# Second block of a two-block transformer kernel: another order of its projection units around the attention heads

### What is the reference?

```python
def spatial_gating(u, v, w_s, b_s, g_v):
    v = layernorm(v, g_v)
    vc = v.reshape(bsz, seq // CHUNK, CHUNK, N_SGU_GROUPS, SGU_GROUP_DIM)   # CHUNK 128, 8 groups
    w = jnp.where(causal[None], w_s, jnp.zeros_like(w_s))
    mixed = jnp.einsum('gts,bcsgd->bctgd', w, vc) + b_s.T[None, None, :, :, None]
    return u * mixed.reshape(bsz, seq, SGU_WIDTH)

def second_block(x, ...):
    h = rmsnorm(x, mix_pre_g[l])
    proj = h @ w_in[l]                      # 1024 x 7176
    u, v_s, q, k, v_a, g_a, g_b, f_logit = jnp.split(proj, IN_SPLITS, axis=-1)
    y_a = spatial_gating(jax.nn.gelu(u), jax.nn.gelu(v_s), w_spatial[l], b_spatial[l], sgu_norm_g[l])
    y_b = forgetting_attention(q, k, v_a, f_logit, b_forget[l])   # 8 heads of 128, causal, with decay
    merged = jax.nn.sigmoid(g_a) * y_a + jax.nn.sigmoid(g_b) * y_b
    x = x + rmsnorm(merged @ w_out[l], mix_post_g[l])
    ...                                     # then a SwiGLU layer
```

### What does the change do?

The `su` units leave the place behind `sv` and become the fillers of the first four attention stages; `ga0` to `gb1` fill the next four stages and the two that only finish heads. `gb2` and `gb3` follow the attention. The `sgu` products move into stages five and six. The combination of the gates is cut into four parts of 256 columns, and the transposes wait for one part each. The row scale is spread behind sv1, and ScalarE splits sv2's slot before it waits for the diagonal. The layer norm of the spatial half is spread over the four `fk` units.

```diff
# order of the units (banks, weight loads and splits follow it)
-    for name, base2 in (("sv", 1024), ("su", 0)):
...
+    SOURCE = {"sv": 1024, "su": 0, "fq": 2048, "fk": 3072, "fv": 4096, "ga": 5120, "gb": 6144}
+    def block2_unit(name):
+        a = SOURCE[name[:2]] + int(name[2]) * 256
+        unit(name, 1, slot_cols(w2in, a, a + 256))
+    for j in range(4):
+        block2_unit(f"sv{j}")
+        if j == 1:
+            unit("scale_b", upper=True)
+    unit("wsT0"), unit("wsT1")
+    unit("sf", 1, slot_cols(w2in, 7168, 7176))
+    for name in ("fq", "fk", "fv"):
         for j in range(4):
-            unit(f"{name}{j}", 1, slot_cols(w2in, base2 + j * 256, base2 + (j + 1) * 256))
-            if name == "sv" and j == 0:
-                unit("scale_b", upper=True)
-        if name == "sv":
-            unit("wsT0"), unit("wsT1")
-    unit("sf", 1, slot_cols(w2in, 7168, 7176))
-    for name, base2 in (("fq", 2048), ("fk", 3072), ("fv", 4096)):
-        for j in range(4):
-            unit(f"{name}{j}", 1, slot_cols(w2in, base2 + j * 256, base2 + (j + 1) * 256))
+            block2_unit(f"{name}{j}")
             if name == "fq" and j == 0:
                 unit("sfT")
     unit("cc")
-    for j in range(4):
-        unit(f"sgu{j}")
-
-    GATE_UNITS = []
-    for name, base2 in (("ga", 5120), ("gb", 6144)):
-        for j in range(4):
-            GATE_UNITS.append(f"{name}{j}")
-            unit(f"{name}{j}", 1, slot_cols(w2in, base2 + j * 256, base2 + (j + 1) * 256))
+    FOX_FILL = ["su0", "su1", "su2", "su3", "ga0", "ga1", "ga2", "ga3", "gb0", "gb1"]
+    for n, name in enumerate(FOX_FILL):
+        block2_unit(name)
+        if n in (4, 5):
+            unit(f"sgu{2 * n - 8}"), unit(f"sgu{2 * n - 7}")
+    block2_unit("gb2"), block2_unit("gb3")
# TensorE
-        def to_fm(ready, value):
+        def to_fm(ready, value, step=0):
 
             e = fm_event[0]
             fm_event[0] += 1
-            pe.wait_ge(sem(ready), value)
             for j in range(4):
+                pe.wait_ge(sem(ready), value + j * step)
...
         for j in range(4):
             tm_unit(f"sv{j}", fm)
-            if j == 0:
+            if j == 1:
                 spread_scale("b")
...
-            tm_unit(f"su{j}", fm)
         fm_unit("sf", fm)
         for name in ("fq", "fk"):
...
+        def spatial_products(js):
+            pe.wait_ge(sem("vn_ready"), 1)
+            for j in js:
+                pe.wait_ge(*evacuated(f"wsT{j % 2}"))
+                begin(f"sgu{j}")
+                qt, half = j // 2, j % 2
+                for a in range(4):
+                    g = 4 * half + a
+                    ins = pe.matmul(bank_of(f"sgu{j}")[:, a * P:(a + 1) * P], wsT[:, g, :],
+                                    v_n[:, qt, g * P:(g + 1) * P], start=True, stop=True)
+                ins.then_inc(unit_done, 1)
         pe.wait_ge(*evacuated("cc"))
         for j in range(4):
             for name in ("fq", "fk", "fv"):
                 pe.wait_ge(*evacuated(f"{name}{j}"))
 
-        def gate_unit(j):
-            if j < len(GATE_UNITS):
-                tm_unit(GATE_UNITS[j], fm)
-
-        attention("fox", gate_unit)
-        to_fm("tm_ready", 3)
+        stage = STAGES["fox"]
+        for m, name in enumerate(FOX_FILL):
+            n = stage[0] + m
+            if n in stage:
+                scores(n)
+            tm_unit(name, fm)
+            if m in (4, 5):
+                spatial_products((2 * m - 8, 2 * m - 7))
+            if n - 1 in stage:
+                turn(n - 1)
+            if n - 2 in stage:
+                values(n - 2)
+        tm_unit("gb2", fm), tm_unit("gb3", fm)
+        to_fm("tm_ready", 3, 1)
# ScalarE
-        act.wait_ge(sem("diagonal_ready"), SCALES.index("b") + 1)
...
+        for j in range(4):
+            ahead(f"sv{j}")
+            if j == 0:
+                act.wait_ge(sem("diagonal_ready"), SCALES.index("b") + 1)
+            rows_out(f"sv{j}", part(v_n, j), ACT.Gelu_apprx_tanh)
...
+                if name == "fk" and j == 1:
+                    act.wait_ge(sem("lnvar_ready"), 1)
+                    act.activation(mv[:, 4:6], mv[:, 4:6], ACT.Sqrt).then_inc(tick(own, "lnstd_ready"), 1)
+        def block2_rows(name):
+            dst = {"su": u_g, "ga": sga, "gb": sgb}[name[:2]]
             ahead(name)
-            rows_out(name, part(dst, j % 4), ACT.Sigmoid)
-
-        attention("fox", gate)
+            rows_out(name, part(dst, int(name[2])), ACT.Gelu_apprx_tanh if name.startswith("su") else ACT.Sigmoid)
+        st = STAGES["fox"]
+        for m, name in enumerate(FOX_FILL):
+            n = st[0] + m
+            if n in st:
+                exps(n)
+            if n - 1 in st:
+                copy_pt(n - 1)
+            block2_rows(name)
+        block2_rows("gb2")
+        rows_out("gb3", part(sgb, 3), ACT.Sigmoid)
+        ahead("gb3")
# VectorE
             ahead(f"sv{j}")
-            if j == 0:
+            if j == 1:
                 scale_rows_ready("b")
             dve.wait_ge(*evacuated(f"sv{j}"))
...
+        def spatial_norm(part):
+            if part == 0:
+                for qt in range(QT):
+                    for a in range(2):
+                        dve.bn_stats(bnv[:, qt, a, :], v_n[:, qt, a * 512:(a + 1) * 512]).then_inc(tick(own), 1)
+            if part == 1:
+                for qt in range(QT):
+                    dve.bn_aggr(mvv[:, qt, :], bnv[:, qt].rearrange("p a s -> p (a s)")).then_inc(tick(own), 1)
+                dve.wait_ge(*last(own))
+                dve.tensor_scalar(mv[:, 4:6], mvv[:, :, 1], EPS, None, ALU.add).then_inc(tick(own, "lnvar_ready"), 1)
+            if part == 2:
+                dve.wait_ge(sem("lnstd_ready"), 1)
+                dve.reciprocal(mv[:, 4:6], mv[:, 4:6]).then_inc(tick(own), 1)
+                dve.wait_ge(*last(own))
+                for qt in range(QT):
+                    dve.tensor_scalar(v_n[:, qt, :], v_n[:, qt, :], mvv[:, qt, 0:1], mv[:, 4 + qt:5 + qt],
+                                      ALU.subtract, ALU.mult).then_inc(tick(own), 1)
+            if part == 3:
+                gsg = gains[:, GAIN["sgu_norm_g_2"], :].unsqueeze(1).to_broadcast((P, QT, D))
+                dve.tensor_tensor(v_n, v_n, gsg, ALU.mult).then_inc(tick(own, "vn_ready"), 1)
+            dve.wait_ge(*last(own))
...
             ahead(f"fk{j}")
             dve.wait_ge(*filled(f"fk{j}"))
             dve.tensor_tensor(k2[:, 2 * j:2 * j + 2, :], two(f"fk{j}"), scaled_pair(), ALU.mult).then_inc(freed(own, f"fk{j}"), 1)
+            spatial_norm(j)
...
-        attention("fox", lambda j: ahead(GATE_UNITS[j]))
-        for j in range(8):
-            dve.wait_ge(*evacuated(GATE_UNITS[j]))
-        dve.tensor_tensor(u_g, u_g, sga, ALU.mult).then_inc(tick(own), 1)
-        dve.tensor_tensor(tm, tm, sgb, ALU.mult).then_inc(tick(own), 1)
-        dve.wait_ge(*last(own))
-        dve.tensor_tensor(tm, tm, u_g, ALU.add).then_inc(tick(own, "tm_ready"), 1)
+        def spatial_gate(js):
+            for j in js:
+                dve.wait_ge(*filled(f"sgu{j}"))
+                qt, half = divmod(j, 2)
+                dve.wait_ge(*evacuated(f"su{2 * half}")), dve.wait_ge(*evacuated(f"su{2 * half + 1}"))
+                for a in range(4):
+                    g = 4 * half + a
+                    u = u_g[:, qt, g * P:(g + 1) * P]
+                    ins = dve.scalar_tensor_tensor(out=u, in0=bank_of(f"sgu{j}")[:, a * P:(a + 1) * P],
+                                                   scalar=vecs2[:, g:g + 1], in1=u, op0=ALU.add, op1=ALU.mult)
+                ins.then_inc(freed(own, f"sgu{j}"), 1)
+        def part(a, j):
+            return a[:, :, j * 256:(j + 1) * 256]
+        def gate_spatial(j):
+            dve.wait_ge(*evacuated(f"ga{j}"))
+            dve.wait_ge(*last(own))
+            dve.tensor_tensor(part(u_g, j), part(u_g, j), part(sga, j), ALU.mult).then_inc(tick(own), 1)
+        def combine(j):
+            dve.wait_ge(*evacuated(f"gb{j}"))
+            dve.wait_ge(*last(own))
+            dve.tensor_tensor(part(tm, j), part(tm, j), part(sgb, j), ALU.mult).then_inc(tick(own), 1)
+            dve.wait_ge(*last(own))
+            dve.tensor_tensor(part(tm, j), part(tm, j), part(u_g, j), ALU.add).then_inc(tick(own, "tm_ready"), 1)
+        st = STAGES["fox"]
+        for m, name in enumerate(FOX_FILL):
+            n = st[0] + m
+            if n in st:
+                maxima(n)
+            ahead(name)
+            if m in (4, 5):
+                spatial_gate((2 * m - 8, 2 * m - 7))
+            if n - 2 in st:
+                finish(n - 2)
+            if m >= 5 and m < 9:
+                gate_spatial(m - 5)
+        combine(0)
+        ahead("gb2")
+        combine(1), combine(2), combine(3)
+        ahead("gb3")
```

More of the change, by code:

```diff
@@ L1872, in _ @@
                 ahead(f"{name}{j}")
-        def gate(j):
-            name = GATE_UNITS[j]
-            dst = sga if name.startswith("ga") else sgb
-            ahead(name)
```

(14 more changed lines are left out.)

### What does the profiler show before the change?

The page is one execution under the profiler, slowest core; times in us unless marked ns, Lnnn a source line. Parts: engine busy times, 40 slices in busy tenths (PEclk is TensorE's granted clock), DMA queues, the critical chain, the costliest instruction groups (busy, mean ns, idle before and its releaser), DMA issues.

```text
span 1284.6 us, 24078 instructions
## 1 busy us (share of the span) xinstructions
PE 1195.6 (93%) x10320; PEld 1101.8 (86%) x10320; DVE 758.9 (59%) x1280; ACT 597.4 (47%) x1004; POOL 38.9 (3%) x44
## 2 busy tenths in 40 slices
PE   5999989999999997899799999989999968999997
PEld 5999878999888776898589998879998856999985
DVE  5556646666547668533566775466554455666744
ACT  4666545444435541322344444355435845444433
POOL 0000000000000102421000000000000000000000
PEclk9999889999999979899799999989999978999999
DMA  9822124876555421000368765634664323676551
GB/s 265 240 87 84 67 67 130 227 198 197 194 182 164 131 66 66 3 4 3 95 185 231 196 196 197 197 113 150 199 196 132 116 82 98 165 196 182 181 195 66
DMA packets 222693, 184.50 MB, mean 144 GB/s; under 512 B 19394, under 2 KB 208080, under 8 KB 222460
## 3 DMA queue, kind: packets, MB, share of 16 engines
q1 hardware_dynamic: 221386, 181.50, 47.2%
q10 hardware_dynamic: 1202, 1.47, 0.3%
HBM read 181.90 MB, written 1.05 MB: 142 GB/s over the span
## 4 chain that ended last, share of the span: by engine, by line
PE 81%; DVE 10%; ACT 4%; DMA 2%; issue 1%; SPq 1%; DVEq 0%; ACTq 0%
PE bank L773 22%; PE bank L774 22%; PE bank L775 21%; DVE w_lo L2005 2%; PE bank L1052 2%; ACT w_hi L1568 1%; PE bank L1270 1%; PE bank L1036 1%; DMA ring<-in_w_ffn_in 1%; PE bank L1254 1%; PE bank L1246 1%; SPq L710 1%; DMA ring<-in_nsa_w_in 1%; PE bank L868 1%; PE bank L916 1%
## 5 line engine op out<-in xcount | busy, mean ns | idle before, releaser
L2005 DVE TENSOR_TENSOR w_lo<-ring,w_hi 128x1024 fp32r<-128x1024 f32 (+1 forms) x326 | 383.1, 1217 | 276.2 <-ACT w_hi L1568 276.1
L1568 ACT ACTIVATE w_hi<-ring 128x1024 fp32r<-128x1024 f32 (+1 forms) x326 | 323.5, 1042 | 422.3 <-PE bank L775 402.2
L773 PE MATMUL bank<-act_hi,w_hi 128*128 128x256 f32 (+1 forms) x1512 | 426.5, 282 | 6.0 <-issue 3.4
L774 PE MATMUL bank<-act_lo,w_hi 128*128 128x256 f32 (+1 forms) x1512 | 423.0, 280 | 0.0
L775 PE MATMUL bank<-act_hi,w_lo 128*128 128x256 f32 (+1 forms) x1512 | 422.5, 279 | 0.0
L773 PEld LDWEIGHTS bank<-act_hi,w_hi 128*128 128x128 f32 (+1 forms) x1512 | 285.9, 189 | 10.3 <-issue 7.9
L774 PEld LDWEIGHTS bank<-act_lo,w_hi 128*128 128x128 f32 (+1 forms) x1512 | 285.9, 189 | 0.2
L775 PEld LDWEIGHTS bank<-act_hi,w_lo 128*128 128x128 f32 (+1 forms) x1512 | 285.3, 189 | 0.2
L773 PE MATMUL bank<-w_hi,act_hi 128*128 128x256 f32 (+1 forms) x448 | 140.1, 313 | 6.6 <-DVE act_lo L2481 4.2
L774 PE MATMUL bank<-w_lo,act_hi 128*128 128x256 f32 (+1 forms) x448 | 137.6, 307 | 0.0
L775 PE MATMUL bank<-w_hi,act_lo 128*128 128x256 f32 (+1 forms) x448 | 137.6, 307 | 0.0
(11 more groups left out here) (312 smaller groups left out, 1293.7 us busy)
## 6 DMA issues: line engine op xcount, KB each, us to landing
ring<-in_w_ffn_in SPq DMA_DIRECT2D x88, 512.0 KB, 5.2
ring<-in_w_in SPq DMA_DIRECT2D x28, 1024.0 KB, 5.2
ring<-in_w_ffn_out SPq DMA_DIRECT2D x22, 1024.0 KB, 4.9
ring<-in_rw_w_in SPq DMA_DIRECT2D x11, 1024.0 KB, 5.2
ring<-in_w_gate SPq DMA_DIRECT2D x22, 512.0 KB, 4.0
ring<-in_w_up SPq DMA_DIRECT2D x22, 512.0 KB, 5.2
ring<-in_w_down SPq DMA_DIRECT2D x11, 1024.0 KB, 4.9
ring<-in_w_o SPq DMA_DIRECT2D x8, 1024.0 KB, 4.9
```

What stands on the lines that cost most here:

```text
L773: pe.matmul(o, ahl[0], bhl[0], start=first, stop=False)
L774: pe.matmul(o, ahl[0], bhl[1], start=False, stop=False)
L1568: act.activation(w_hi[:, (m % SPLITS) * SLOT + lo:(m % SPLITS) * SLOT + hi], ring[:, r * SLOT + lo:r * SLOT + hi], copy).then_inc(tick(own ...
L2005: dve.tensor_tensor(w_lo[:, c], ring[:, r * SLOT + lo:r * SLOT + hi], w_hi[:, c].bitcast(F32), ALU.subtract).then_inc(tick(own, "lo_ready" ...
```

### How long did it take before?

| | |
|---|---|
| time, median of 3 runs | 1289.92 us (1289.08 to 1290.86) |
| profiled execution: its time, its span | 1286.45 us, 1284.6 us |
| busy share: PE, PEld, DVE, ACT | 93%, 86%, 59%, 47% |
| mean granted TensorE clock | 0.964 of full speed |
| chain that ended last: PE, DVE, ACT | 81%, 10%, 4% |
| one projection unit at full clock (start to start of the splits that follow sv1, sv2, sv3) | 5.65 us |
| one attention stage with its unit (start to start of the copies of two heads) | 8.4 to 8.5 us |
| `w_hi` and `w_lo` of one slot | 2.0 us and 2.36 us |
| `L2595`, `L2596`, `L2598`, the combination of the gates | 2.3 us each |
| end of the last gate unit, start of the first product of `wo2_0` | 1037.3 us, 1058.2 us |

### What did the forecast say?

TensorE was taken to set the time where the change acts, with idle stretches at the block's start and behind the last gate unit. The terms -7 - 1 + 5 - 10 give -13 us, so 1277.0 us, range 1272.5 to 1283.

### Faster or slower?

New time over old: 0.9897, so faster.

The kernel after takes 1280.42 us (median of six runs, 1274.35 to 1283.19), the kernel before 1290.39 us in the same comparison (six runs, 1288.04 to 1295.53). The ratio is 0.9897, 95% interval [0.9871, 0.9922], so the change saves 10 to 17 us by its interval. The two medians alone are 10.0 us apart, a ratio of 0.9923, at the edge of that interval. The profiled execution of the kernel after took 1282.11 us with a span of 1280.3 us and a mean granted clock of 0.966.

A forecast was written before the change was run, and what follows sets the result against it.

The forecast's parts named there:

- The start: Block's start: sv1 follows sv0 at once instead of TensorE standing 5.2 us and restarting at the lower clock; about 7 us saved.
- The small wait: Before fq0: a further wait of 1.2 us goes, as transposes of the spatial weights cover its split; -1 in the sum.
- The entry of the attention: Ahead of the attention: TensorE waits about 4.2 us, 4.1 us of products return in stages, clock 2 us; 5 us lost.
- The tail: Last gate unit to wo2_0, 20.9 us before: about 6 us behind gb3, 1.5 us for the clock; 10 us saved.
- The stages: Attention stages have room: ScalarE works about 7 of 8.4 us, VectorE about 4, 7.6 in two with the spatial gate.
- the strongest way to slower: Ten attention stages lose pace, 1.5 us each; with late wait and low clock +15 us, 1292 us; slower by over 0.2%: 0.02.

### Why was the prediction right, and where its terms were not?

The prediction was 1277.0 us, 13 us under the kernel before, in a range of 1272.5 to 1283. Measured were 1280.42 us in the median, 10 us less, and a ratio of 0.9897 [0.9871, 0.9922], which is 13 us with an interval of 10 to 17. The main cause is that two idle stretches of TensorE were filled: 7 us at the block's start, and 11 us between the last gate unit and the end of wo2; 6.4 us were lost between them, at the entry of the attention. From the block's first transposes to the end the kernel after takes 435.1 us; the two traces of the kernel before take 447.5 and 449.4. The terms, from the traces, in us:

| term | predicted | against the first trace of before | against the second |
|---|---|---|---|
| start: sv1 runs in the wait for the row scale | -7 | -7.5 | -7.1 |
| the wait of 1.2 us, and the units up to `cc` | -1 | 0.0 | -1.0 |
| entry of the attention and its stages | +5 | +6.4 | +6.4 |
| tail, last gate unit to the end of wo2 | -10 | -10.7 | -11.4 |
| first FFN unit behind it | none | -0.6 | -1.2 |
| sum | -13 | -12.4 | -14.3 |

That the sum comes within 1.3 us of both comparisons is in part luck. The loss at the entry is 1.4 us above its term; the tail is 0.7 to 1.4 us better than its own, and another 0.6 to 1.2 us were gained in a place that the sum doesn't hold.

**The start: right.** It was said that sv1 would follow sv0 at once, where TensorE stood 5.2 us for the diagonal and then ran sv1 at half clock. The kernel before with this part alone took 1286.67 us against 1296.96 (ratio 0.9931 [0.9905, 0.9956]), and the stretch from the block's first transposes to those of the spatial weights shrank from 34.4 us (34.0 in the second trace) to 27.3. Two thirds of it is the wait, the rest the clock that stayed at 1.00. In the kernel after TensorE still waits 0.6 us there for a split, ahead of sv2.

**The small wait: gone, but its place and its reason were misread.** It was said that a wait of 1.2 us before fq0 would go, as the transposes of the spatial weights would cover the split behind it. In the trace of the kernel before that wait stands ahead of su3, three units behind those transposes, and what held su3's split up was the layer norm of the spatial half, which stood ahead of it on VectorE:

```profile
886.51 2.29 DVE L2540 TENSOR_TENSOR arena<-arena 128x2048 f32<-128x2048 f32 x1
888.72 2.56 DVE L2005 TENSOR_TENSOR w_lo<-ring,w_hi 128x1024 fp32r<-128x1024 f32 x4
```

```profile
890.09 0.36 PE L773 MATMUL bank<-w_hi,act_hi 128*128 128x256 f32 x1 [1.19 <-DVE w_lo L2005]
```

The kernel after spreads the norm over the four fk units, and between the transposes of the spatial weights and `cc` its trace shows no wait at all. (This part was not run by itself.) The table shows 0.0 against the first trace because the gain is cancelled there by the pace of the fq and fk units, 5.44 us in that trace and 5.65 us in that of the kernel after; against the second trace, where they take 5.65 us too, it is 1.0 us.

**The entry of the attention: right in kind, the clock mis-sized.** It was said that the spatial products had covered the evacuation of fv3, and that without them TensorE would wait about 4.2 us, do the 4.1 us of products later and lose 2 us to a fallen clock. The wait is 3.96 us. The products add 3.6 us, two stages of 10.3 us instead of 8.55. Before, the wait of 1.65 us and the products together took 5.6 us. The clock costs 4.5 us, not 2, which makes 6.4 us more than before: with matmuls of no use filling the wait, the first stage took 7.54 us instead of 12.05 us and the block 430.8 us instead of 435.1 (ratio 0.9864 [0.9838, 0.9890]; by the ratios alone this isn't clear of the noise). This is the step that failed in size. Two us is what a fallen clock cost at the start of the kernel before, where it was low for 6.8 us, 5.1 of them under work. Here it was low for 10.2 us, 9.4 of them behind TensorE's restart at 948.07. The Trainium skill, TensorE: Matmul & The Clock Gate, section "HAM oscillation — how this bites in real kernels", counts half of the throttled time as loss. The trace agrees: half of 9.4 us is 4.7 us, and 4.5 us were lost.

With fv3 and the cumulative sum evacuated ahead of the split, the wait was 0.54 us, and the kernel took 1273.39 us (ratio 0.9819 [0.9794, 0.9843]). So the change leaves 5 to 7 us lying here (4.9 us by the traces of the whole block, 6.2 at the entry, 7.0 by the medians), by the order of a split and two copies on VectorE.

**The tail: right, within 1.5 us.** Predicted were 6 us from the end of gb3 to wo2_0 and 1.5 us for the clock; measured are 5.8 us and 1.4 us (the wo2 products take 24.2 us instead of 22.8; in the second trace of the kernel before they take 23.8). With the combination put back in one piece behind gb3, that stretch is 11.5 us and the whole block 5.0 us longer (ratio 0.9929 [0.9902, 0.9956]). The remaining 6 us or so of the tail come, by subtraction, from the fillers in the two stages that only finish heads and from gb2 and gb3 behind them, which cover the waits of 3.5 and 1.0 us for heads' outputs; that part was not run by itself.

**The stages: right.** They keep their pace of 8.55 us, except for one unit that takes 5.9 us instead of 5.7. The danger of the strongest way to slower, gelu, sigmoid and exp in turn on ScalarE, did not come about: the stages with su units take as long as those with gates. In a stage with an su unit ScalarE is busy for 6.8 us of 8.55. VectorE, reckoned at 7.6 us in the two stages with the spatial gate, is busy for 5.8 and 6.5 us in the two stages behind those products.

**Why the medians show 10 and the traces 12 to 14.** Runs of the same kernel lie up to 9 us apart, and the interval of the ratio, 10 to 17 us, holds both figures. The two profiled executions of the kernel before differ by 8 us in span, 6 of it ahead of the block.

### What carries over to other kernels?

Price an idle stretch of the matrix engine twice: its length, and half of the low-clock time behind it, read off the windows; here a wait of 4.0 us cost 8.5. A low clock can follow a short wait too: one of 0.54 us was still followed by 3.4 us of it. When work is moved away, look for what it covered: the products that were moved had hidden an evacuation which stood in VectorE's queue behind a split that nobody needed yet. Look for a last elementwise step over a whole tensor, and cut it into the parts in which its consumer takes it; here the cut alone gave 5 of the 11 us at the tail. Two traces of one kernel can differ by nearly as much as the change under study, here by 8 us of span; take a second one of the kernel before, and compare from a common point on.

### What did the runs show of the hardware?

The same FFN units of the first block took 5.44 us in one execution of the kernel before (48 matmuls of 256 columns, 113 ns each) and 5.65 us (118 ns) in another execution of it and in five executions of changed kernels, all at a granted clock of 1.00. Over both FFNs of that block it is about 7 us, as much as the start's term in this change. The level isn't one of the whole execution: in the first trace of the kernel before the fq and fk units of the second block take 5.44 us and the fv units 5.65, and in the other six traces the fq and fk units take 5.65 and the fv units 5.44. What sets the level stays open.

The clock fell to half ahead of the attention at the same place, 4 us behind the start of `cc`, in two kernels: in the kernel after, when TensorE had waited 3.2 of the 3.96 us, and in the one with the two copies ahead of the split, 2.7 us after it had ended a wait of 0.54 us. It stayed low for 10.2 us in the first case and 3.4 us in the second. With 34 matmuls in the wait of the kernel after it did not fall. Nor did it in the kernel before, where `cc`, 16 spatial products, a wait of 1.65 us, 16 more and the first scores follow each other. In the second case TensorE had done the narrow matmuls of `cc` (8 columns) and the first scores (some of them of 8 partitions) just before; whether these had a part in it wasn't tried.
